# A gather ring of eight slots instead of ten, and half of the output projection kept in SBUF

**Trace summary.** One profiled execution on the slowest core, in us unless ns is written; L12 is line 12 of the kernel. 1 busy time (PEld: TensorE's weight loads), 2 busy tenths in 40 slices (PEclk: granted clock), 3 DMA queues, 4 the chain that ended last, 5 costly groups with the idle time before them and its releaser, 6 DMA issues.

```text
span 3308.8 us, 45391 instructions
## 1 busy us (share of the span) xinstructions
PE 2367.5 (72%) x15412; PEld 1175.1 (36%) x15412; DVE 2300.8 (70%) x6374; ACT 1452.3 (44%) x4685; POOL 1137.5 (34%) x1028
## 2 busy tenths in 40 slices
PE   7667777687776788667776777767677588775555
PEld 5454334243341434333343333424234143441111
DVE  5279646897569875797357975588757886579554
ACT  2324543345434465344443445334543445434443
POOL 0013333334333334333233333333333333334442
PEclk9878888788897989879888788888888697887777
DMA  8579999999999999999999999999999999999997
GB/s 312 200 283 403 418 421 419 421 417 419 420 419 407 416 409 393 419 420 419 420 420 419 403 419 420 419 413 418 416 420 412 406 411 405 420 419 395 419 421 331
DMA packets 203869, 1328.61 MB, mean 402 GB/s; under 512 B 24093, under 2 KB 38349, under 8 KB 49014
## 3 DMA queue, kind: packets, MB, share of 16 engines
q0 software_dynamic: 147456, 1073.81, 78.6%
q1 hardware_dynamic: 56182, 251.91, 19.2%
HBM read 1321.41 MB, written 6.51 MB: 401 GB/s over the span
## 4 chain that ended last, share of the span: by engine, by line
DMA 41%; DVE 24%; PE 18%; ACT 6%; issue 5%; POOL 2%; POOLq 0%; ACTq 0%; SPq 0%; DVEq 0%
DMA ringbuf<-in_p_uv,IDX 38%; DVE ringbuf L1652 11%; PE PS L881 9%; POOL ringbuf L554 2%; DMA WB<-in_p_wi 2%; PE PS L673 2%; ACT v_th L1193 2%; PE PS L848 1%; PE PS L820 1%; DVE I L1545 1%; ACT DIAG L1205 1%; ACT v_w L1198 1%; DMA BM<-skew 1%; DVE T L1543 1%; DVE EQ L1589 1%
## 5 line engine op out<-in xcount | busy, mean ns | idle before, releaser
L554 POOL DMA_INDIRECT ringbuf<-in_p_uv,IDX x1024 | 1137.3, 1111 | 2142.5 <-PE PS L881 1768.7
L881 PE MATMUL PS<-ringbuf,DIAG 64*64 64x512 f32 x8192 | 1288.5, 756 | 744.0 <-ACT DIAG L1205 721.1
L1652 DVE SCALAR_TENSOR_TENSOR ringbuf<-ringbuf,H 128x1024 f32<-128x1024 f32 x1024 | 1234.3, 1222 | 642.9 <-DMA ringbuf<-in_p_uv,IDX 612.7
L881 PEld LDWEIGHTS PS<-ringbuf,DIAG 64*64 64x64 f32 x8192 | 310.4, 157 | 1448.0 <-ACT DIAG L1205 987.2
L1190 ACT ACTIVATE v_sq<-v_y 128x2 f32<-128x2 f32 x512 | 104.1, 203 | 1401.6 <-DVE ringbuf L1652 1381.0
L1198 ACT ACTIVATE v_w<-v_th,v_g 128x1 f32<-128x1 f32 x1024 | 340.8, 380 | 48.0 <-ACT v_th L1193 0.4
L1193 ACT ACTIVATE v_th<-v_sq,v_y 128x1 f32<-128x1 f32 x1024 | 340.3, 379 | 17.2
L1205 ACT ACTIVATE DIAG<-fold,v_w 128x64 f32<-128x64 f32 x1024 | 300.8, 341 | 16.7
L848 PEld LDWEIGHTS PS<-HT,WB 128*128 128x128 f32 x1856 | 223.3, 200 | 64.2 <-issue 51.0
L848 PE MATMUL PS<-HT,WB 128*128 128x128 f32 x1856 | 234.1, 287 | 1.6 <-DMA WB<-in_p_wq 1.5
L673 PE MATMUL PS<-WB,HT 128*128 128x256 f32 (+2 forms) x816 | 181.9, 379 | 48.7 <-DMA WB<-in_p_wi 48.7
(11 more groups left out here) (277 smaller groups left out, 2228.2 us busy)
## 6 DMA issues: line engine op xcount, KB each, us to landing
WB<-in_p_wq SPq DMA_DIRECT2D x58, 1024.0 KB
WB<-in_p_wi SPq DMA_DIRECT2D x37, 1024.0 KB
WB<-in_p_ada SPq DMA_DIRECT2D x36, 1024.0 KB
WB<-in_p_wo SPq DMA_DIRECT2D x30, 1024.0 KB
ringbuf<-in_p_uv,IDX POOLq DMA_INDIRECT x1024
WF<-in_p_ada SPq DMA_DIRECT2D x12, 1024.0 KB, 8.8
WB<-in_p_wi SPq DMA_DIRECT2D x14, 768.0 KB
SKT<-in_p_sk SPq DMA_DIRECT2D x64, 128.0 KB
```

Source lines behind the costliest of these rows:

```text
L554: pool.indirect_dma_start(out=ring[n % RING], out_offset=None, in_=table, in_offset=bass.IndirectOffsetOnAxis(ap=IDX[:, k % 2, s:s + 1], a ...
L881: mm = pe.matmul(PS[half:half + HALF, 2 * c + r, :], DIAG[r * HALF:(r + 1) * HALF, (n + q) % DIAGS, :], row[r * HALF:(r + 1) * HALF, D + c ...
L1652: dve.scalar_tensor_tensor(row, row, GELU_T, H2[:, k % 2, :], ALU.mult, ALU.mult, accum_out=Y[:, b, q:q + 1]).then_inc(dotted, 1)
```

**Timings so far.**

| | before |
|---|---|
| time, median of 3 runs | 3313.14 us (3309.66 to 3314.4) |
| the profiled execution, its own time | 3310.64 us |
| its span in the trace | 3308.8 us |
| PE busy | 2367.5 us (72%) |
| DVE busy | 2300.8 us (70%) |
| ACT busy | 1452.3 us (44%) |
| POOL busy | 1137.5 us (34%) |
| bytes moved | 1328.61 MB, mean 402 GB/s |
| chain that ended last | DMA 41%, DVE 24%, PE 18%, ACT 6%, issue 5% |

**Reference program.**

```python
for l in range(DEPTH):
    mod = c_act @ w_ada[l] + b_ada[l]
    sh1, sc1, g1, sh2, sc2, g2 = jnp.split(mod, 6, axis=-1)
    h = rms_norm(x, norm1_gain[l]) * (1.0 + sc1[:, None]) + sh1[:, None]
    y = token_mixer(h, ...)        # window attention, S5 scan, MLA; ends with y @ w_out
    x = x + g1[:, None] * y
    h = rms_norm(x, norm2_gain[l]) * (1.0 + sc2[:, None]) + sh2[:, None]
    x = x + g2[:, None] * peer_ffn(h, peer_wq[l], peer_subkeys[l], peer_u[l], peer_v[l])

def peer_ffn(h, wq, subkeys, u_tab, v_tab):       # 8 heads, 2 x 128 sub-keys, top 16
    q = (hf @ wq).reshape(T, PEER_HEADS, 2, PEER_DKEY // 2)
    scores = jnp.einsum('thjd,hjkd->thjk', q, subkeys)
    top_s, top_i = lax.top_k(scores, PEER_TOPK)
    cand = top_s[:, :, 0, :, None] + top_s[:, :, 1, None, :]
    best_s, best_c = lax.top_k(cand.reshape(...), PEER_TOPK)
    ...                                           # 128 experts and gates for each token
    act = jax.nn.gelu(jnp.einsum('td,tkd->tk', xt, u_tab[et]))
    return jnp.einsum('tk,tkd->td', gt * act, v_tab[et])
```

**Patch.** The ring has eight slots. The 16 KB a partition hold KEEP, chunks 0 and 1 of the output projection, loaded once a layer; chunks 2 and 3 still come through WB for each tile. The first tile's four extra buffers now take ring slots 4 to 7. In SP's order chunks 2 and 3 move to where 0 and 1 were, in the attention stage. The small vectors of a pair have four buffers instead of five.

```diff
@@ -46,7 +46,8 @@
 GROUPS_OF = [(1, 1, 2, 2, 2)] + [(BATCH,) * (PH // BATCH)] * (TILES - 1)
 LOT = BATCH * TOPK
 PAIRS = SLOTS // 2
-RING = 10
+RING = 8
+KEPT = 2
 FIRST = 4
 DIAGS = 4
 HALF = P // 2
@@ -220,7 +221,7 @@
             order += ada[:8] + wi + [("uk", j, 0), ("glu", j, 0)] + ada[8:]
         else:
             order += wi + [("uk", j, 0), ("glu", j, 0)] + ada
-        order += [("wo", j, i) for i in range(4)] + [("wq", j, i) for i in range(8)]
+        order += [("wo", j, i) for i in range(KEPT, 4)] + [("wq", j, i) for i in range(8)]
     return order
 
 
@@ -257,6 +258,7 @@
         SN = place("SN", [P, SJ, P])
         CS = place("CS", [P, SJ, P])
         WB = place("WB", [P, 2, CHUNK])
+        KEEP = place("KEEP", [P, KEPT, CHUNK])
         SKT = place("SKT", [P, 2, 2 * P])
         DIAG = place("DIAG", [P, DIAGS, HALF])
         fold = place("fold", [P, HALF])
@@ -280,7 +282,7 @@
         NMX = place("NMX", [P, 4])
         DEN = place("DEN", [P, 2 * HEADS])
         RDN = place("RDN", [P, 2 * HEADS])
-        Y, SQY, TH, G, W = (place(f"v_{s}", [P, RING // 2, 2]) for s in ("y", "sq", "th", "g", "w"))
+        Y, SQY, TH, G, W = (place(f"v_{s}", [P, (RING + 1) // 2, 2]) for s in ("y", "sq", "th", "g", "w"))
         SU = place("SU", [P, BATCH])
         eye = CPK[:, CP_EYE:CP_EYE + P]
         SEL = CPK[:, CP_SEL:CP_SEL + P]
@@ -344,6 +346,7 @@
         bm_in = [sem(f"bm_in{b}") for b in range(2)]
         ring_in = [sem(f"ring_in{b}") for b in range(RING)]
         w_done = sem("w_done")
+        keep_in, keep_done = sem("keep_in"), sem("keep_done")
         ad_dot, ad_ev, ad_mm, ad_out, ad_gain, modc = (
             sem(s) for s in ("ad_dot", "ad_ev", "ad_mm", "ad_out", "ad_gain", "modc"))
         k_act, k_dve, bw_tp, bw_ev, tab_f, tab = (sem(f"s5_{s}") for s in ("k_act", "k_dve", "bw_tp", "bw_ev", "tab_f", "tab"))
@@ -422,6 +425,12 @@
                 else:
                     src, w = a[f"p_{kind}"][l, :, i * CHUNK:(i + 1) * CHUNK], CHUNK
                 sp.dma_start(weights(n)[:, 0:w], src).then_inc(w_in[slot[n]], 16)
+
+            def keep(l):
+                if l:
+                    sp.wait_ge(keep_done, KEPT * T * l)
+                for i in range(KEPT):
+                    sp.dma_start(KEEP[:, i, :], a["p_wo"][l, :, i * CHUNK:(i + 1) * CHUNK]).then_inc(keep_in, 16)
 
             def keys(j, i):
                 m = PH * j + i
@@ -481,7 +490,7 @@
             for j in range(TILES):
                 l, t = divmod(j, T)
                 mine = order[16:18] if j == 0 else order[number[("wi", j, 0)]:number[("glu", j, 0)] + 1]
-                late = order[number[("glu", j, 0)] + 1:number[("wo", j, 2)]]
+                late = order[number[("glu", j, 0)] + 1:number[("wq", j, 0)]]
                 for c in mine:
                     if c == ("wi", T, 2):
                         sp.wait_ge(mx_ev, 8 * j)
@@ -491,6 +500,8 @@
                     chunk(c)
                     if c == ("wi", j, 1):
                         load_x(j)
+                        if j == T:
+                            keep(1)
                         if j >= 2:
                             store_f(j - 2)
                 n = (t + 1) * P
@@ -502,7 +513,7 @@
                 sp.wait_ge(carried, 2 * (j + 1))
                 sp.wait_ge(y_mm, 2 * (j + 1))
                 for b in range(HEADS + 1):
-                    if b == 2:
+                    if b == 2 and len(late) > ahead:
                         chunk(late[ahead])
                     if j == T - 1 and b == 2:
                         sp.wait_ge(mla_tp, 3 * (j + 1))
@@ -512,12 +523,14 @@
                         sp.wait_ge(lmax, 12 * j + b - 1 if b >= 2 else (12 * j if b == 1 else 12 * (j - 1) + 6))
                     sp.dma_start(BM[:, m % 2, 0:n], bass.AP(skew.tensor, b * P * (TOEP + 1) + P - 1 + S - n, [[TOEP, P], [1, n]]))\
                         .then_inc(bm_in[m % 2], 16)
-                    if 2 <= b <= len(late) - ahead:
+                    if 2 <= b < len(late) - ahead + 1:
                         chunk(late[ahead + b - 1])
+                    if j == 0 and b == HEADS:
+                        keep(0)
                 for c in late[ahead + HEADS:]:
                     chunk(c)
                 if j == 0:
-                    for c in [("wo", 0, 2), ("wo", 0, 3), ("wq", 0, 0), ("wq", 0, 1)]:
+                    for c in [("wq", 0, 0), ("wq", 0, 1)]:
                         chunk(c)
                     keys(0, 0)
                     keys(0, 1)
@@ -528,8 +541,6 @@
                     keys(0, 6)
                     keys(0, 7)
                 else:
-                    chunk(("wo", j, 2))
-                    chunk(("wo", j, 3))
                     for i in range(8):
                         chunk(("wq", j, i))
                         keys(j, i)
@@ -808,8 +819,13 @@
                         last.then_inc(mx_tp, 1)
                 for i in range(4):
                     yield at(j, 35 + i)
-                    n = number[("wo", j, i)]
-                    pe.wait_ge(w_in[slot[n]], turn[n])
+                    if i < KEPT:
+                        pe.wait_ge(keep_in, 16 * KEPT * (l + 1))
+                        wt, used = KEEP[:, i, :], keep_done
+                    else:
+                        n = number[("wo", j, i)]
+                        pe.wait_ge(w_in[slot[n]], turn[n])
+                        wt, used = weights(n), w_done
                     if i == 0:
                         pe.wait_ge(bw_ev, 2 * (l + 2 if j == T - 1 else l + 1))
                         pe.wait_ge(mx_ev, KD * (j + 1))
@@ -817,9 +833,9 @@
                     if i >= 2:
                         pe.wait_ge(wo_res, 4 * j + i - 1)
                     for k in range(KD):
-                        last = pe.matmul(PS[:, 6 + i % 2, 0:WIDE], HT[:, k, :], weights(n)[:, k * WIDE:(k + 1) * WIDE],
+                        last = pe.matmul(PS[:, 6 + i % 2, 0:WIDE], HT[:, k, :], wt[:, k * WIDE:(k + 1) * WIDE],
                                          start=(k == 0), stop=(k == KD - 1))
-                    last.then_inc(w_done, 1)
+                    last.then_inc(used, 1)
                 yield at(j, 41)
                 pe.wait_ge(n2_h, j + 1)
                 for k in range(KD):
@@ -1185,7 +1201,7 @@
 
             def pair(k, i):
                 m = PAIRS * k + i
-                b = m % (RING // 2)
+                b = m % ((RING + 1) // 2)
                 act.wait_ge(dotted, 2 * m + 2)
                 act.activation(SQY[:, b, :], Y[:, b, :], ACT.Square, scale=GELU_S / GELU_T).then_inc(squared, 1)
                 act.wait_ge(squared, m + 1)
@@ -1500,7 +1516,10 @@
                 for i in range(4):
                     yield at(j, 36 + i)
                     cols = slice(i * WIDE, (i + 1) * WIDE)
-                    dve.wait_ge(w_done, number[("wo", j, i)] + 1)
+                    if i < KEPT:
+                        dve.wait_ge(keep_done, KEPT * j + i + 1)
+                    else:
+                        dve.wait_ge(w_done, number[("wo", j, i)] + 1)
                     if i == 0:
                         dve.wait_ge(ad_out, ada_done(l, 2))
                         dve.wait_ge(mx_tp, 2 * (j + 1))
```

**Estimate beforehand.** The prediction took the kernel to be bound by DMA: 3313 us, less 30 us for the saved transfers, plus 40 us for the smaller ring, gives 3323 us, with a range of 3296 to 3347 us.

**Effect.** Change in run time: -0.41%.

The kernel with eight slots and the kept chunks took 3299.79 us, median of 7 runs (3296.71 to 3302.92), against 3313.66 us for the kernel before in the same measurement: 13.9 us less, ratio 0.9959 (95% interval 0.9949 to 0.9968). It became faster where 3323 us, slower by 10 us, had been forecast. The profiled execution has a span of 3298.0 us, against 3308.8.

The account below looks back on a forecast made before the run.

Parts of the forecast that it names:

- DMA bounds the kernel: Outside the first three slices nearly every slice runs at 416 to 421 GB/s; in the mixer stretch DMA share is full.
- the saved bytes are worth 30 us: Output projection: twelve megabyte chunk transfers go, 12.58 MB, which at 420 GB/s is 30 us, all in DMA-bound stretches.
- PE's waits for the kept chunks give nothing extra: Output projection: PE's 15.1 us of waits for those chunks are paid inside the 30 us saved and add no gain.
- the smaller ring costs DMA time where DVE sets the pace in the routing: Routing stretches: DVE, busy over 18.5 us of 20, lags behind the gathers; eight slots are used up earlier than ten.
- this costs 40 us: Smaller ring, whole kernel: ten groups of dips make 50 us, taken as 40 us after weight chunks and new small dips.
- the price of a dip: Where ten slots are already used up, DMA engines idle for two more gathers, 2 x 1.05 MB at 420 GB/s, 5 us.
- about ten groups of short falls of the DMA rate: Over the kernel, about ten separate groups of short dips in DMA share, a few microseconds each, with ten slots.
- weight chunks that fill gaps: Where weight chunks are under way during a dip, they fill part of the 5 us gap; no separate size given.
- new small dips: Where ten slots just sufficed, eight bring a new small dip; no separate size given.
- The way to the other side: DVE backlog seldom reaches eight slots without weight chunks filling the gap: loss some 15 us, 3298 us; no chance of its own.

**Why the prediction was wrong.**

**The main cause of the measured time.** The kernel became 13.9 us faster (3313.7 to 3299.8 us) because twelve transfers of 1.05 MB fewer go through DMA engines that are full for most of the time. With those transfers left out alone, and ten slots, it took 3279.6 us against 3310.0, 30.4 us less. The ring of eight takes about half of it back: with eight slots alone it took 3330.3 us, 20.4 us more.

**That DMA bounds the kernel, and the saved bytes are worth 30 us: right.** The 16 gathers beside an output projection take 44 to 45 us instead of 49 to 51, at the same 414 to 420 GB/s. The reading behind it was too wide, though: of the 37 slices of the profile's page that follow the first three, 25 and not nearly all run at 416 to 421 GB/s.

**That PE's waits for the kept chunks give nothing extra: right.** The 15.1 us of waiting for the projection's chunks are gone, and the gain of the transfers alone is still 30 us.

**That the smaller ring costs DMA time where DVE sets the pace in the routing: right in place.** Take the first 40 gathers of each tile, during which the second half of that tile's routing runs on DVE, and count the time short: their length, less the time in which 420 GB/s would have moved their bytes. It grew by 19 us (21.9 to 41.2) and not at all outside these stretches. Nearly all of it lies in two places of eight gathers in each stretch, where DVE is busy for 94% of the time in both kernels. With a part of the routing left out, so that DVE had 7 to 11 us less to do in each of them, eight slots cost 5.3 us over ten (3312.3 against 3307.0 us) instead of 20.4.

**That this costs 40 us: wrong, and the step that failed is the price of a dip.** The prediction counted about ten groups of short falls of the DMA rate and charged each with two whole gathers, 5 us, since with the ring already used up two slots less would leave the DMA engines idle for two more gathers. That made 50 us, taken down to 40 for weight chunks that fill gaps and for new small dips. The count was about right: with ten slots DMA is short by 0.7 us or more in twelve of these sixteen places. The price was not. Those twelve lose 0.8 us more each with eight slots, 10 us in all, and four places that ten slots had covered lose 2.0 us each, 8 us in all; no place loses two whole gathers. That makes 18 us in these places and, with the ring as the only change, 20.4 us of time. The new dips, a side remark of the prediction, cost nearly as much as the old ones.

Why a place where the ring was used up doesn't lose two gathers stays open. Weight chunks may fill part of the gap, as the prediction said: 40 gathers are 42 MB of the 48 MB that the fifth tile's routing stretch moves. But no run took the chunks away, so that isn't shown. Nor is the time short all idleness: the DMA engines were busy about 11 us less in the routing stretches, and in the rest of the 19 us they were busy at a lower rate.

**The way to the other side** that the prediction named was a loss of only some 15 us and 3298 us, if the backlog of gathers that DVE has not read yet seldom reached eight slots without weight chunks filling the gap. The numbers came, a loss of 16 to 20 us and 3299.8 us. The condition is not what the trace shows: with eight slots DMA runs short in all sixteen places, by 0.4 to 4.2 us. So the closeness of 3298 to the measured time is in part luck.

**What to carry to other kernels.**

When a kernel is bound by DMA, a transfer taken away is worth its full time at the running rate: twelve of 1.05 MB gave 30.4 us. The first prefetch slots taken away cost time only where another engine sets the pace, and there the slot's own transfer time was an upper bound and not the price. Two slots of 2.5 us each cost 1.1 us on average in each of sixteen such places, and more where the longer ring had sufficed (2.0 us) than where it was already used up (0.8 us). How far a place falls short with the long ring therefore doesn't tell what the shorter one will lose; one run with a slot less does more: here nine slots cost 9 us, eight cost 20. The bargain has an edge, though, and that line doesn't show it: with six slots the kernel took 275 us more.

**What was not expected of the hardware.**

- The edge itself. With eight slots the gathers alone, at the end of the kernel, run at 420 GB/s, with six at 343 to 366, where a gather takes a median of 10.1 us from issue to landing and at least 6.8. The Trainium skill, "DMA: Bandwidth & Descriptors", section "Anatomy of one DMA — SWDGE (gpsimd) path", gives 2.0 us plus the bytes at 436 GB/s for one DMA on this path; worked out for 1.05 MB that is an estimate of 4.4 us. The quickest gathers here, among other traffic, took 5.8 to 6.8 us, and here the measurement decides.
- DMA engines that are busy and move less. With six slots their share of busy time is 0.94 at 355 GB/s, where 1.01 goes with 420: the share falls by 7% and the bytes by 15%. Why isn't shown.
- Relief of DVE that doesn't last. With 3 to 4 us of DVE work taken out of each lot of two heads, 114 us in all, the kernel with ten slots gains 3.0 us. In the first 40 gathers of the tiles the time short falls by 10.7 us, and 7.1 us of that come back in the stretches between, most of it in the third tile (7.7 to 12.7 us) and the last (3.6 to 7.8). Which wait takes it back isn't shown.
